# S5 outputs computed as rows with inputs and states stationary in four column strips, then turned back

### Which function is being tuned?

```python
bu = einsum('blgp,gnp->blgn', u, b_bar)                # complex
_, hs = associative_scan(_scan_combine, (a_seq, bu), reverse=reverse)
y = (einsum('blgn,gpn->blgp', real(hs), c_re)
     - einsum('blgn,gpn->blgp', imag(hs), c_im))
...
y_s = gelu(y_f + y_r + s5_d * ug)
...
mod = silu(cond) @ w_ada + b_ada                       # the modulation
```

### Which lines change?

The outputs of the four groups are now computed transposed. The inputs `u` and the states `h` are the stationary operands, 32 columns wide (24 real ones and 8 of padding), one group in each strip of 32 output rows; `m` and `cc` move, 128 columns. ScalarE copies the resulting rows from PSUM after its last swap of the block (`output_rows`), and TensorE turns them back by a transpose one block later (`turn_outputs`), after which VectorE copies them out as before. The states of the second direction are written in reverse order, in a second VectorE instruction; the kernel rows are stored with taps reversed. In TensorE's order of a block, outputs and modulation now come last, behind the kernel rows and the turned weights. VectorE makes the input tables ahead of taking outputs. At the end of the stage the last states come ahead of the next to last outputs.

```diff
@@ -1640,6 +1640,7 @@
 N_ADA = ADA2 - ADA1
 
 ADA_FIRST = 6
+PAD = 32 - NCW
 GATES = 2 * KT
 T_RING = 6
 ada_block = lambda b: ADA_FIRST + (N_ADA - ADA_FIRST) * b // (N_BLOCKS - 1)
@@ -1668,17 +1669,21 @@
         gt, gsw = f("g_tmp", [P, DG, NCW]), f("g_swapped", [P, DG, NCW])
         gd, gs = f("g_in", [P, DG, POS5]), f("g_scan", [P, DG, POS5])
         decay = f("scan_decay", [P, DG, POS5])
-        pq, psw, h = f("pq", [P, 2, DG, NCW]), f("p_swapped", [P, DG, NCW]), f("h_block", [P, DG, NCW])
+        pq, psw = f("pq", [P, 2, DG, NCW]), f("p_swapped", [P, DG, NCW])
+        h_padded, y_rows = f("h_block", [P, DG * NCW + PAD]), f("y_rows", [P, P])
+        h = h_padded[:, 0:DG * NCW].rearrange("p (n c) -> p n c", c=NCW)
         fin, h0 = f("s5_first", [P, 2, G_S5]), f("h0", [P, 2, G_S5])
         tab = f("s5_records", [P, T_RING, 2, RECORD])
         ada_raw = f("ada_raw_2", [P, ADA_RAW, KT, P])
         bank = K.ps("s5_banks", [P, 8, 512], st)
         x = bank[:, 0:GB, 0:2 * X5].rearrange("p g (d c) -> p d g c", d=2)
         turned = bank[:, 5:7, :].rearrange("p b (g c) -> p (b g) c", c=P)
-        y_ps = bank[:, 7, 0:GB * NCW].rearrange("p (n c) -> p n c", c=NCW)
+        y_rows_ps = bank[:, 7, 0:P]
+        y_ps = bank[:, 7, P:2 * P].rearrange("p (n c) -> p n c", c=32)[:, :, 0:NCW]
         rows_ps = bank[:, 4, 0:KS * P_S5]
-        mod_ps = bank[:, 7, GB * NCW:GB * NCW + N_ADA]
+        mod_ps = bank[:, 7, 2 * P:2 * P + N_ADA]
         s_t = [K.sem(f"s5_t_{i}") for i in range(T_RING)]
+        s_yt, s_ytc = K.sem("s5_y_rows"), K.sem("s5_y_rows_copied")
         s_h0, s_gate = K.sem("s5_h0_in"), K.sem("gate_read")
         gate_ps = lambda j: bank[:, j % GB, 0:W]
         q0 = K.place["ga", 0]
@@ -1734,7 +1739,7 @@
 
                 def load_inputs(b):
                     if b >= U_RING:
-                        sync.wait_ge(s_yr, b - U_RING + 1)
+                        sync.wait_ge(s_yt, b - U_RING + 1)
                     sync.dma_start(u[:, b % U_RING, :, 1:1 + NU5], K.scratch_u[b].rearrange("t p g c -> (t p) g c")).then_inc(s_u[b % U_RING], 16)
 
                 def store_outputs(b):
@@ -1747,7 +1752,7 @@
                     sync.dma_start(K.scratch_k[b].rearrange("g p k c -> (g p) k c"), ks[:, :, :]).then_inc(s_kd, 16)
                     sync.wait_ge(s_kd, 16 * (b + 1))
                     if b >= M_RING:
-                        sync.wait_ge(s_y, b - M_RING + 1)
+                        sync.wait_ge(s_yt, b - M_RING + 1)
                     rows = K.scratch_k[b]
                     for g in range(GB):
                         src = bass.AP(tensor=rows.tensor, offset=rows.offset + g * 32 * KS * P_S5, ap=[[P_S5, L5], [KS * P_S5, P_S5], [1, L5 * P_S5]])
@@ -1829,7 +1834,7 @@
 
                     pool.wait_ge(s_cs, b + 1)
                     if b >= CC_RING:
-                        pool.wait_ge(s_y, b - CC_RING + 1)
+                        pool.wait_ge(s_yt, b - CC_RING + 1)
                     if b:
                         pool.wait_ge(s_cc, b)
                     now = cc[:, b % CC_RING, :, :, :]
@@ -1844,6 +1849,7 @@
                     pool.tensor_tensor(now, now, ctmp[:, :, :, :], ALU.subtract).then_inc(s_cc, 1)
 
                 pool.memset(decay[:, :, :], 0.0)
+                pool.memset(h_padded[:, :], 0.0)
                 pool.drain().then_inc(s_zero, 1)
                 for b in range(NB + 1):
                     if b < NB:
@@ -1900,19 +1906,21 @@
 
                     if b:
                         pe.wait_ge(s_yr, b)
-                    if b + 1 < NB:
-                        modulation(ada_block(b), ada_block(b + 1))
                     pe.wait_ge(s_m[b % M_RING], 16 * GB * (b // M_RING + 1))
                     pe.wait_ge(s_h, b + 1)
-                    back = slice(None, None, -1)
-                    a = 1 + NCW + NCX
                     for g in range(GB):
-                        pe.matmul(y_ps[:, g, :], m[:, b % M_RING, g, :], u[:, b % U_RING, g, a:a + NCW][:, back], start=True, stop=False, skip_group_check=True)
-                        for d in range(2):
+                        taps = m[:, b % M_RING, g, :].rearrange("p (t c) -> p t c", c=P_S5)[:, ::-1, :]
+                        pe.matmul(y_rows_ps[32 * g:32 * g + 32, :], u[:, b % U_RING, g, X_WIN[0]:X_WIN[0] + 32], taps, start=True, stop=False, skip_group_check=True)
+                    for d in range(2):
+                        for g in range(GB):
                             n = d * GB + g
-                            order = back if d else slice(None)
-                            mm = pe.matmul(y_ps[:, g, :], flat(late(b, n)), h[:, n, order], start=False, stop=d == 1, skip_group_check=True)
-                    mm.then_inc(s_y, 1)
+                            mm = pe.matmul(y_rows_ps[32 * g:32 * g + 32, :], h_padded[:, n * NCW:n * NCW + 32], flat(late(b, n)), start=False, stop=d == 1, skip_group_check=True)
+                    mm.then_inc(s_yt, 1)
+
+                def turn_outputs(b):
+
+                    pe.wait_ge(s_ytc, b + 1)
+                    pe.transpose(bank[:, 7, P:2 * P], y_rows[:, :], K.ident[:, :]).then_inc(s_y, 1)
 
                 def gates(first, end):
                     for j in range(first, end):
@@ -1937,13 +1945,21 @@
                 for b in range(NB):
                     if b + 1 < NB:
                         chunk_inputs(b + 1)
-                    if b:
-                        outputs(b - 1)
+                    if b >= 2:
+                        turn_outputs(b - 2)
                     if b + 1 < NB:
                         kernel_rows(b + 1)
                     if b + 2 < NB:
                         turn_weights(b + 2)
+                    if b:
+                        outputs(b - 1)
+                        if b + 1 < NB:
+                            pe.wait_ge(s_ytc, b)
+                    if b + 1 < NB:
+                        modulation(ada_block(b), ada_block(b + 1))
+                turn_outputs(NB - 2)
                 outputs(NB - 1)
+                turn_outputs(NB - 1)
 
             @block.scalar
             def _(act):
@@ -1958,12 +1974,19 @@
                     if b:
                         act.wait_ge(s_kd, 16 * b)
                         act.wait_ge(s_kj, b)
-                    act.activation(ks[:, :, :].rearrange("p k c -> p (k c)"), rows_ps, ACT.Copy).then_inc(s_ks, 1)
+                    act.activation(ks[:, :, :], rows_ps.rearrange("p (k c) -> p k c", c=P_S5)[:, ::-1, :], ACT.Copy).then_inc(s_ks, 1)
 
                 def swap(dst, src, sign=-1.0):
 
                     act.activation(dst[0:64], src[64:P], ACT.Copy, scale=-sign)
                     return act.activation(dst[64:P], src[0:64], ACT.Copy, scale=sign)
+
+                def output_rows(b):
+
+                    act.wait_ge(s_yt, b + 1)
+                    if b:
+                        act.wait_ge(s_y, b)
+                    act.activation(y_rows[:, :], y_rows_ps, ACT.Copy).then_inc(s_ytc, 1)
 
                 def signs(b):
 
@@ -2018,6 +2041,9 @@
                     swap(edge_swapped[:, :], edge[:, :, 1]).then_inc(s_esw, 1)
                     act.wait_ge(s_pq, b + 1)
                     swap(psw[:, :, :], pq[:, 1, :, :], 1.0).then_inc(s_psw, 1)
+                    if b:
+                        output_rows(b - 1)
+                output_rows(NB - 1)
                 act.wait_ge(s_psw, NB)
                 act.wait_ge(s_first, NB)
 
@@ -2036,8 +2062,10 @@
 
                     dve.wait_ge(s_psw, b + 1)
                     if b:
-                        dve.wait_ge(s_y, b)
-                    dve.tensor_tensor(h[:, :, :], pq[:, 0, :, :], psw[:, :, :], ALU.add).then_inc(s_h, 1)
+                        dve.wait_ge(s_yt, b)
+                    for rows, order in ((slice(0, GB), slice(None)), (slice(GB, DG), slice(None, None, -1))):
+                        last = dve.tensor_tensor(h[:, rows, :], pq[:, 0, rows, :][:, :, order], psw[:, rows, :][:, :, order], ALU.add)
+                    last.then_inc(s_h, 1)
 
                 def take_outputs(b):
                     dve.wait_ge(s_y, b + 1)
@@ -2062,6 +2090,7 @@
                 table_ready(dve, 1)
                 input_tables(1)
                 lows(7, GATES)
+                dve.wait_ge(s_zero, 1)
                 dve.wait_ge(s_h0, 16)
                 dve.wait_ge(s_d, 32)
                 for g in range(GB):
@@ -2089,10 +2118,10 @@
                     o.then_inc(s_gt, 1)
                     if b:
                         states(b - 1)
+                    if b + 2 < NB:
+                        input_tables(b + 2)
                     if b >= 2:
                         take_outputs(b - 2)
-                    if b + 2 < NB:
-                        input_tables(b + 2)
 
                     dve.wait_ge(s_swapped, b + 1)
                     dve.tensor_tensor(ysum[:, :, 0:SLOTS], sums[:, :, :, 0], swapped[:, :, :], ALU.add)
@@ -2115,8 +2144,8 @@
```

(2 more changed lines are left out.)

### What did one profiled run look like?

The page is one execution under the profiler, slowest core; times in us unless marked ns, Lnnn a source line. Parts: engine busy times, 40 slices in busy tenths (PEclk is TensorE's granted clock), DMA queues, the critical chain, the costliest instruction groups (busy, mean ns, idle before and its releaser), DMA issues. The chain is left out here.

```text
span 1449.0 us, 30991 instructions; the slowest of 8 cores (1427.8 to 1449.0 us)
## 1 busy us (share of the span) xinstructions
PE 1112.0 (77%) x10810; PEld 917.8 (63%) x10810; DVE 906.4 (63%) x1980; ACT 581.3 (40%) x1258; POOL 468.8 (32%) x546
## 2 busy tenths in 40 slices
PE   3604987878877878878998678579777877689997
PEld 1203675556656755676666578468776777679996
DVE  5883867564756577565223237797988715656764
ACT  3242364435533363326433234222222207465653
POOL 1593125032313313141514154676676510000000
PEclk9756998789989899789999878655555559889999
DMA  8704120002000201002323358344444227847774
GB/s 247 247 1 156 44 81 24 23 15 74 16 17 16 74 15 32 16 30 59 77 57 67 73 157 234 111 114 138 115 120 123 70 53 201 295 150 236 244 247 151
DMA packets 91112, 152.83 MB, mean 105 GB/s; under 512 B 24400, under 2 KB 60640, under 8 KB 90832
## 3 DMA queue, kind: packets, MB, share of 16 engines
q1 hardware_dynamic: 73408, 144.20, 33.1%
q10 hardware_dynamic: 16896, 5.24, 1.7%
q0 software_dynamic: 656, 1.42, 0.8%
HBM read 136.91 MB, written 13.93 MB: 104 GB/s over the span
## 5 line engine op out<-in xcount | busy, mean ns | idle before, releaser
L284 PE MATMUL bank<-hn,w_pair 128*128 128x396 bf16 (+5 forms) x2112 | 368.2, 325 | 13.0 <-DVE k_ch L1471 6.4
L284 PEld LDWEIGHTS bank<-hn,w_pair 128*128 128x128 bf16 x2112 | 207.8, 103 | 122.7 <-issue 38.3
L260 ACT ACTIVATE w_pair<-w_raw 128x1024 bf16<-128x1024 f32 x156 | 162.7, 1047 | 140.3 <-PE tail_bank L284 30.4
L269 DVE TENSOR_TENSOR w_pair<-w_raw,w_pair 128x1024 bf16<-128x1024 f32 (+1 forms) x113 | 145.6, 1289 | 111.8 <-ACT w_pair L260 108.8
L269 POOL TENSOR_TENSOR w_pair<-w_raw,w_pair 128x1024 bf16<-128x1024 f32 x43 | 91.6, 2130 | 324.2 <-ACT w_pair L260 323.5
L1892 PE MATMUL s_banks<-u_block,w 128*128 128x137 f32 x256 | 60.0, 423 | 62.3 <-ACT w L1954 59.7
L1892 PEld LDWEIGHTS s_banks<-u_block,w 128*128 128x128 f32 x256 | 56.5, 320 | 67.6 <-issue 67.6
L284 PE MATMUL tail_bank<-hn,w_pair 128*128 128x192 bf16 x1056 | 92.0, 250 | 7.0 <-DVE hn L2339 4.1
L284 PEld LDWEIGHTS tail_bank<-hn,w_pair 128*128 128x128 bf16 x1056 | 88.6, 99 | 10.5 <-issue 10.0
L1471 DVE SCALAR_TENSOR_TENSOR k_ch<-bank,conv_w_t,k_ch 128x128 f32<-128x128 f32 (+1 forms) x256 | 76.4, 353 | 18.2 <-ACT k_ch L1302 12.1
L1471 DVE SCALAR_TENSOR_TENSOR v_ch<-bank,conv_w_t,v_ch 128x128 f32<-128x128 f32 (+1 forms) x256 | 76.9, 353 | 13.1 <-ACT v_ch L1302 5.9
(11 more groups left out here) (388 smaller groups left out, 2343.2 us busy)
## 6 DMA issues: line engine op xcount, KB each, us to landing
w_raw<-in_w_gu SPq DMA_DIRECT2D x44, 512.0 KB, 5.0
w_raw<-in_w_qkvz SPq DMA_DIRECT2D x32, 512.0 KB, 3.9
ada_raw<-in_w_ada SPq DMA_DIRECT2D x24, 512.0 KB, 3.9
ada_raw<-in_w_ada_rows SPq DMA_DIRECT2D x16, 512.0 KB, 5.9
w_raw<-in_w_down SPq DMA_DIRECT2D x16, 512.0 KB, 4.8
u_block<-scratch_u SPq DMA_DIRECT2D x16, 320.0 KB, 3.9
x_t<-in_x SPq DMA_DIRECT2D x8, 560.0 KB, 18.0
scratch_u<-k_ch ACTq DMA_DIRECT2D x16, 272.0 KB, 3.5
```

Of the source, the lines that this page charges most:

```text
L260: act.activation(K.w_pair[:, q % PAIRS, 0, 0:kt, :], K.w_raw[:, q % RAW, 0:kt, :], ACT.Copy).then_inc(K.w_high, 1)
L269: eng.tensor_tensor(K.w_pair[:, q % PAIRS, 1, 0:kt, :], K.w_raw[:, q % RAW, 0:kt, :], K.w_pair[:, q % PAIRS, 0, 0:kt, :], ALU.subtract).th ...
L284: mm = pe.matmul(out, K.w_pair[:, q % PAIRS, w, k, :], x(a, k), start=begin and i == 0, stop=end and i == n - 1)
```

### How fast was the old version?

| what | value |
|---|---|
| median of 3 runs | 1448.43 us (1447.36 to 1451.12) |
| the profiled execution, own time / span of slowest core | 1450.75 / 1449.0 us |
| spans of the eight cores | 1427.8 to 1449.0 us |
| mean granted TensorE clock, die 0 / die 1 | 0.819 / 0.822 |
| the S5 reduce `slot_sums`, one a block: first and last start | 900.7 and 1157.3 us |
| first matmul of the tail | 1190.68 us |
| busy in 1000 to 1050 us: PE / DVE / ACT / POOL | 39.39 / 43.46 / 14.67 / 32.58 us |
| granted TensorE clock in 1000 to 1050 us | 0.53 |

### What did the forecast say?

VectorE was taken to bound the middle of the S5 stage and TensorE alone its end. From 1448.4 us, 9 at the end and 3 over 14 middle blocks came off, giving 1436; predicted 1437 us, range 1427 to 1449.

### Faster or slower?

The edit cost 1.0% of the run time.

| what | before | with the change |
|---|---|---|
| median | 1447.89 us (4 runs) | 1464.72 us (4 runs) |
| ratio of the two | | 1.0105, interval 1.0078 to 1.0131 |
| profiled execution, own time / span of slowest core | 1450.75 / 1449.0 us | 1466.16 / 1464.6 us |
| last gate product of the first block to that of the last | 903.49 to 1160.13: 256.6 us | 902.88 to 1192.17: 289.3 us |
| from there to the first matmul of the tail | 30.6 us | 18.2 us |

The change is slower by 1.05%. In some executions the cores of one or both dies show a lower granted clock and take longer (with the change 1474.85 us, against 1462.15 to 1466.16 us in the three others): medians include these, while ratios, intervals and the two times given of one kernel with work left out (two of its four runs, 1465.87 and 1497.35 us, were such) do not.

A forecast was written before the change was run, and what follows sets the result against it.

The forecast's parts named there:

- VectorE sets the pace in the middle and TensorE only at the end: S5 stage: VectorE is busy 43.46 of 50 us in the middle, TensorE idles in every block and sets the pace at the end.
- The end of the stage: With modulation a block earlier, the stage's end moves from VectorE's last output copy at 1186.19 to near 1177: 9 us less.
- Twelve matmuls in strips: At the end of the stage: should cost 1.6 us, judged by eight in strips that took 1.08 us.
- the loads of `m`: End of the stage: four loads, issued from 1171.36 over 2.51 us, land near 1175, and the last `m` binds.
- turned outputs come about 7.2 us after the gate products: Blocks without a wait: chunk inputs start 2.65 us after the last gate product and take 3.87 us, outputs following at 7.2.
- the sum over 14 blocks: Middle: 2.3 us more in blocks without a wait, somewhat less in blocks that waited; counted as 3 us of gain.
- putting the tables first is a gain: Middle: tables ahead of the copy, and the store issued earlier, remove VectorE's 18.0 us of waits for the output store.
- The way to a loss that the prediction named: All 14 blocks pay 2.3 us, 32 against 18 us removed; end returns 4: 1458 us. Slower by over 0.3%: chance 0.10.

### Why was the prediction wrong?

The forecast was 1437 us, 11 us faster; the measured time is 1464.72 us, 17 us slower than the 1447.89 us of the kernel before.

**The main cause.** TensorE turns the outputs of a block only behind the next chunk inputs, and VectorE, which takes them in the middle of its block, waits for that: 49.3 us over the loop, where it had waited 18.0 us for the output store. With nothing but the turn moved ahead of the chunk inputs the kernel took 1423.3 us instead of 1464.7, and the wait was gone. Most of the lost time shows behind that wait, where GpSimd slows VectorE: from the slot states (the first instruction after the copy of the outputs) to the next gate products a block took 12.31 us instead of 10.54, and 10.56 with the turn moved. The move returns more than the whole loss of 17 us; the strips, the row copies, the transposes and the late modulation, all still in it, did not keep that kernel from being 1.7% faster than the one before.

**That VectorE sets the pace in the middle and TensorE only at the end** held as far as TensorE's work goes: its busy time in the loop over the blocks fell by 33.3 us while the loop grew by 32.7 us (24.6 us on the mean of the eight cores). But with the change the path of nearly every block runs through TensorE's chunk inputs, as the prediction also said.

**The end of the stage, forecast 9 us shorter,** was 12.3 us shorter (30.6 to 18.2 us from the last gate products to the tail; 10.9 us on the mean of the eight cores). Twelve matmuls in strips took 1.51 us there, 1.6 was forecast. The last outputs began 5.5 us after the loads of `m` began to issue, where about 4 had been assumed, held by a copy that waited for a store.

**That turned outputs come about 7.2 us after the gate products** held within 0.2 us: the slot states, right behind their copy, started after 7.11 us in a block of the middle and after 6.98 us on average.

**The step that failed: the sum over 14 blocks, "3 us of gain".** It set the blocks that had waited before against those that had not, counted that stretch alone, and took the rest of a block as fixed. Measured: the stretch with the wait grew by 6.1 us over 15 blocks instead of shrinking, and the rest grew by 26.6 us (on the mean of the eight cores 2.4 and 22.2 us). So the stretch that was counted was a few us off, and the part put at nothing held most of the loss.

VectorE's slow instructions explain how. In the kernel before, GpSimd built a block's output weights only after the late outputs, and 56.5 of their 103.7 us fell between gate products and slot states, much of it beside VectorE's tables: two of the tables' products took 1504 ns each on average there and 838 ns with the change. With the change only 9.5 us of the output weights fell there. In 11 of the 12 blocks that have both tables and outputs the tables run undisturbed and are done 2.8 to 3.7 us after the gate products, and then VectorE idles until the transpose, at about 7 us. GpSimd's scaled weights begin 6 us after the gate products and its output weights 10.8 us after them (medians), so VectorE's short instructions behind the slot states meet them: the scan took 1259 ns instead of 798, each of the last two products 1115 instead of 639 (means from 925 to 1155 us). Idle time and slowing used to overlap, and now they add up.

**Is it the wait or the slowing?** Both, and the wait comes first. With only the turn moved, and GpSimd's work beginning as late after the gate products as in the changed kernel, the slowed stretch fell back by itself from 12.31 to 10.56 us a block. With half of GpSimd's output weights left out the changed kernel took about 1452 us, and the kernel before the change, with the same part left out, 1421.6: less work on GpSimd makes both faster, but the gap grows from 17 to 30 us. With the output weights held back until the gate products the changed kernel took 1467.4 us, no less than without that edit, but there the slowing behind the slot states stayed (12.10 us), so this run does not weigh the two.

**That putting the tables first is a gain**, as it removes the wait for the store, was wrong. In the kernel before, that piece alone gave 1460.9 us, 0.64% slower: the tables then met GpSimd's output weights in all 12 blocks that have both (in one block 2.93 and 3.48 us for work that took 1.29 and 1.23 us with GpSimd idle).

**The way to a loss that the prediction named,** that every block pays for the turn, was the right one in kind. It was priced at 1458 us, as it too left the rest of the block as it was.

**What stays open.** The wait without the rest of the change has not been tested. It was put into the kernel before, on top of the tables first, and that kernel took 1464.3 us against 1460.9 for the tables first alone; but the tables, slowed by GpSimd, lasted longer than the wait in every block that has them, and VectorE idled for it once, 8.1 us. There GpSimd waited 60.4 us for the late outputs, before the change 26.1 us and with it 9.1 us. That it is the earlier outputs which let the output weights run behind the slot states fits the traces but was not isolated. Whether the turn moved ahead would gain more with the tables put back was not tried.

On the slowing, the Trainium skill, page "SBUF — State Buffer", section "SBUF: two separate sides", says that a VectorE operation with two SBUF inputs and a GpSimd operation that reads SBUF contend for a shared port pair: the one that starts first has it for its whole instruction, and the other blocks. The traces agree: products of two SBUF tensors stretch (the last products 639 ns before, 1115 ns with the change, on average), while those that read one operand from PSUM stay (the gate products 250 and 248 ns) and the reduce of one input stays at 2020 ns.

### What carries over to other kernels?

When a result is handed back one block later, look at what its producer does in its instruction order before it: a cheap instruction (0.3 us) behind an expensive one that waits for the consumer's own block makes the consumer wait in every block. Put ready work ahead of work that still waits. And when a serial engine is slowed by another one, a wait is not a local term: sum the whole block, since idle time that used to hide the slowing can end up beside it. A wait added as a test is only a test if the trace shows the engine idle in it.

### What did the runs show of the hardware?

The outputs in strips, 24 records, took 0.87 us in the middle at a granted clock of 1.00 (2.4 GHz) and 1.51 us at the end at 0.50 (1.2 GHz); the old form took 5.29 us at 0.50 and 3.84 us at 0.71. TensorE's granted clock in the loop was 0.58 before, 0.65 with the change and 0.66 with the turn moved ahead, for 33 to 41 us less of busy time. The gain missed the instructions that VectorE waits for: in a block of the middle the chunk inputs, 16 records after 4.35 us of idle time, ran at 0.51 and took 3.99 us, and the outputs behind them at 1.00.

Leaving out half of GpSimd's output weights of the kernel before lowered GpSimd's busy time in the loop from 166.7 to 96.1 us and VectorE's from 214.2 to 167.0 us, for the same 399 instructions of VectorE (210.3 to 168.5 us on the mean of the eight cores): 47 us of what the profile shows as VectorE's work had been time held up by GpSimd.
